# Summing expert_u's halves on ScalarE and VectorE, with eight expert dots moved beside expert_u

**Profiler page.** The page is one execution under the profiler, slowest core; times in us unless marked ns, Lnnn a source line. Parts: engine busy times, 40 slices in busy tenths (PEclk is TensorE's granted clock), DMA queues, the critical chain, the costliest instruction groups (busy, mean ns, idle before and its releaser), DMA issues.

```text
span 1651.8 us, 30034 instructions
## 1 busy us (share of the span) xinstructions
PE 1612.2 (98%) x9740; PEld 1434.1 (87%) x9740; DVE 1021.3 (62%) x2174; ACT 895.6 (54%) x1633; POOL 1110.2 (67%) x604
## 2 busy tenths in 40 slices
PE   8989999999999999999999999999999999999998
PEld 7867899999999999999999797978888786788887
DVE  6274478997788877888888578552223467432223
ACT  5565555555555554555555568245555656455454
POOL 4815778999877754332224576458888895588886
PEclk9999999999999999999999999999999999999999
DMA  6633545666655568998988452135555563255553
GB/s 223 182 103 124 184 167 191 209 210 203 213 181 172 176 228 327 321 333 308 313 319 303 147 179 92 39 109 190 191 190 178 166 203 105 101 189 193 187 195 118
DMA packets 92531, 320.72 MB, mean 194 GB/s; under 512 B 10528, under 2 KB 10528, under 8 KB 92192
## 3 DMA queue, kind: packets, MB, share of 16 engines
q1 hardware_dynamic: 82272, 284.00, 51.7%
q0 software_dynamic: 9216, 33.56, 5.3%
q10 hardware_dynamic: 960, 2.13, 0.4%
HBM read 318.04 MB, written 1.05 MB: 193 GB/s over the span
## 4 chain that ended last, share of the span: by engine, by line
PE 86%; DVE 5%; ACT 3%; DMA 2%; issue 2%; POOL 2%; ACTq 0%; SPq 0%; DVEq 0%; POOLq 0%
PE col L977 12%; PE acc L679 7%; PE acc L680 7%; PE acc L681 7%; PE col L1332 7%; PE col L981 7%; PE acc L1019 5%; PE col L1336 4%; PE acc L1023 3%; PE col L1019 3%; PE mb L1019 3%; DMA w_raw<-in_expert_v 2%; PE col L1023 1%; PE col L716 1%; PE mb L1023 1%
## 5 line engine op out<-in xcount | busy, mean ns | idle before, releaser
L2153 POOL TENSOR_TENSOR w_lo<-w_raw,w_hi 128x1024 fp32r<-128x1024 f32 (+2 forms) x394 | 932.3, 2382 | 270.6 <-ACT w_hi L1548 242.4
L1548 ACT ACTIVATE w_hi<-w_raw 128x1024 fp32r<-128x1024 f32 (+1 forms) x539 | 565.6, 1052 | 274.7 <-DMA w_raw<-in_expert_v 98.1
L977 PE MATMUL col<-hT,w_hi 128*128 128x448 f32 x1024 | 232.9, 369 | 0.0
L977 PEld LDWEIGHTS col<-hT,w_hi 128*128 128x128 f32 x1024 | 183.1, 189 | 12.3
L2947 DVE TENSOR_TENSOR w_lo<-w_raw,w_hi 128x1024 fp32r<-128x1024 f32 x128 | 156.4, 1223 | 0.2 <-ACT w_hi L1548 0.2
L3236 DVE TENSOR_REDUCE mb<-col 128x256 f32<-128x512 f32 x64 | 44.8, 700 | 180.4 <-PE col L1336 180.4
L981 PEld LDWEIGHTS col<-hT,w_lo 128*128 128x128 f32 x1024 | 133.8, 191 | 4.0
L981 PE MATMUL col<-hT,w_lo 128*128 128x224 f32 x1024 | 133.9, 273 | 0.0
L1332 PE MATMUL col<-hT,w_hi 128*128 128x512 f32 x512 | 128.9, 392 | 1.8 <-DVE hT L2451 1.8
L1019 PE MATMUL acc<-W,w_hi 128*128 128x448 f32 x512 | 127.1, 369 | 1.3 <-DVE W L2898 0.9
L2325 POOL DMA_INDIRECT expert_rows<-in_expert_v,sparse_in x32 | 46.2, 1444 | 118.2 <-DVE W L2898 62.8
(11 more groups left out here) (622 smaller groups left out, 3432.6 us busy)
## 6 DMA issues: line engine op xcount, KB each, us to landing
w_raw<-in_expert_u SPq DMA_DIRECT2D x128, 512.0 KB, 3.2
w_raw<-in_expert_v SPq DMA_DIRECT2D x128, 512.0 KB, 6.5
w_raw<-in_w_mlp SPq DMA_DIRECT2D x128, 512.0 KB, 3.2
w_raw<-in_w_in SPq DMA_DIRECT2D x24, 512.0 KB, 3.7
w_raw<-in_w_qkv_o SPq DMA_DIRECT2D x24, 512.0 KB, 3.9
w_raw<-in_w_query SPq DMA_DIRECT2D x16, 512.0 KB, 3.3
w_raw<-in_w_gate SPq DMA_DIRECT2D x16, 512.0 KB, 3.2
w_raw<-in_w_qkv_e SPq DMA_DIRECT2D x12, 512.0 KB, 4.2
```

What stands on the lines that cost most here:

```text
L977: mm(both, wh[:, k, :], hT[:, :, k, 0:DENSE], start=k == 0, stop=k == KD - 1, skip_group_check=True)
L1548: f(w_hi[:, s, 0:w], w_raw[:, s, 0:w], ACT.Copy).then_inc(sem(f"hi{s}"), 1)
L2153: g.tensor_tensor(w_lo[:, s, 0:w], w_raw[:, s, 0:w], w_hi[:, s, 0:w].bitcast(F32), ALU.subtract).then_inc(sem(f"lo{s}"), 1)
```

**Timings so far.**

| what | before |
|---|---|
| median of three runs | 1653.14 us (1652.88 to 1656.24) |
| profiled execution, its span | 1653.51 us, 1651.8 us |
| TensorE busy, granted clock | 98% of the span, 0.996 |
| VectorE, ScalarE, GpSimd busy | 62%, 54%, 67% |
| VectorE reduction of the halves, L2708, x128 | mean 632 ns; idle ahead of it 46.7 us, 40.6 for TensorE |
| VectorE low part of a weight chunk, 1024 columns, L2947 | mean 1223 ns |
| ScalarE high part of a weight chunk, 1024 columns, L1548 | mean 1052 ns |
| gate stage, 430 to 598 us of the span (168.00 us) | TensorE busy 167.06, VectorE 142.37, ScalarE 86.67, GpSimd 131.52 us; DMA share 0.55 |
| value stage, 650 to 700 us (50.00 us) | TensorE busy 49.06, VectorE 42.31 us; DMA share 0.92 |
| TensorE waiting for others, 595 to 925 us | 0.9 us for VectorE's W, 0.4 for ScalarE's W, 1.2 at the end of the stage |

**Task.**

```python
best, pos = lax.top_k(cand, PEER_TOPK)
idx = jnp.take_along_axis(cand_idx, pos, axis=-1)
g = jax.nn.softmax(best, axis=-1)
u = expert_u[idx]
act = jax.nn.gelu(jnp.einsum('td,thkd->thk', xc, u), approximate=False)
w = (g * act)
out = jnp.einsum('thk,thkd->td', w, expert_v[idx])
```

**Change tried.** The sum of the two halves is made by two engines: ScalarE copies the second half from PSUM to SBUF (col_lo), and VectorE adds it to the first half. The first eight gathers of rows of expert_u move from the value stage to steps 12, 17, ..., 47 of the gate stage, all into buffer 2. Their dots are a plain product on VectorE at steps 13, 18, ..., 48, and a row sum by ScalarE's copy with an accumulated output one step later. The gained rows (sparse_ready) are made at step 10. The 24 other dots, the gelu of the dots and the row sums are spread anew over the value stage. The split hidden state lies in its own, narrower buffer (hTe, 224 columns), which leaves room for col_lo.

```diff
-DOT_AT = [4 + 54 * j // (SLOTS - 1) for j in range(SLOTS)]
-WEIGHTS_AT = 62
-ROW_AT = [63 + 60 * j // (SLOTS - 1) for j in range(SLOTS)]
-SPARSE_GELU = 15
+EARLY = 8
+GATHER_STEP = [12 + 5 * i for i in range(EARLY)]
+DOT_STEP = [13 + 5 * i for i in range(EARLY)]
+DOT_AT = [2 + 46 * i // (SLOTS - EARLY) for i in range(SLOTS - EARLY)]
+WEIGHTS_AT = 56
+ROW_AT = [57 + 64 * j // SLOTS for j in range(SLOTS)]
+SPARSE_GELU = 14
...
-BUFFER_OF = [0, 1, 2] * 3 + [0, 1, 2, 3] * 5 + [0, 1, 4] + [3, 0, 1, 4] * (SLOTS // 4)
+BUFFER_OF = [2] * EARLY + [0, 1, 2] * 2 + [0, 1, 2, 3] * 4 + [0, 1] + [3, 4, 0, 1] * (SLOTS // 4)
...
+            def lo_half(q, r):
+                used(act, U0 + q, r)
+                f(col_lo[:, q % 2, :], col[q % 2][:, DENSE:2 * DENSE], ACT.Copy).then_inc(
+                    sem("u_half"), 1)
             def u_chunk(q, r):
                 split(U0 + q + AHEAD, r)
+                lo_half(q, r)
...
+            def product_sum(i):
+                rows_ = expert_rows[BUFFER_OF[i]]
+                act.wait_ge(sem("row_product"), i + 1)
+                f(rows_[:, :], rows_[:, :], ACT.Copy, accum_out=sparse_dot[:, i:i + 1]).then_inc(
+                    sem("tile_used"), 1)
...
                 split(U0 + HALF + s + AHEAD)
+                lo_half((HALF + s) % 4, (HALF + s) // 4)
+                if s - 1 in DOT_STEP:
+                    product_sum(DOT_STEP.index(s - 1))
...
+                    for n in range(HALF, NKEYS):
+                        rest(U0 + n % 4, n // 4)
+                        if n - HALF in GATHER_STEP:
...
+                            expert_tile(GATHER_STEP.index(n - HALF))
...
-                used(dve, U0 + n)
+                dve.wait_ge(sem("u_half"), n + 1)
...
-                v.tensor_reduce(sum_ps[n % 2],
-                                col[n % 2][:, 0:2 * DENSE].rearrange("p (a s) -> p s a", a=2),
-                                AX_X, ALU.add).then_inc(sem("u_sum"), 1)
+                v.tensor_tensor(sum_ps[n % 2], col[n % 2][:, 0:DENSE], col_lo[:, n % 2, :],
+                                ALU.add).then_inc(sem("u_sum"), 1)
...
+                if i < EARLY:
+                    v.tensor_tensor(rows_[:, :], rows_[:, :], sparse_h[:, :], ALU.mult).then_inc(
+                        sem("row_product"), 1)
+                else:
+                    v.tensor_tensor_reduce(rows_[:, :], rows_[:, :], sparse_h[:, :], 1.0, 0.0, ALU.mult,
+                                           ALU.add, sparse_dot[:, i:i + 1]).then_inc(
+                        sem("tile_used"), 1)
...
+                if s == 10:
+                    sparse_ready()
+                if s in DOT_STEP:
+                    expert_dot(DOT_STEP.index(s))
```

More of the change, by code:

```diff
@@ L297, in program @@
         hT_hi, hT_lo = hT[:, 0], hT[:, 1]
+        hTe = at("hTe", HT, [P, 2, KD, DENSE], F32R)
+        col_lo = at("col_lo", HT + 8 * KD * DENSE, [P, 2, DENSE])
         misc_at = [MISC]
@@ L976, in u_chunk @@
                 for k in range(KD):
-                    mm(both, wh[:, k, :], hT[:, :, k, 0:DENSE], start=k == 0, stop=k == KD - 1,
+                    mm(both, wh[:, k, :], hTe[:, :, k, :], start=k == 0, stop=k == KD - 1,
                        skip_group_check=True)
@@ L980, in u_chunk @@
                 for k in range(KD):
-                    m = mm(both[:, 0, :], wl[:, k, :], hT_hi[:, k, 0:DENSE], start=False,
+                    m = mm(both[:, 0, :], wl[:, k, :], hTe[:, 0, k, :], start=False,
                            stop=k == KD - 1, skip_group_check=True)
@@ L1715, in _ @@
                             act.wait_ge(sem("fullT"), k + 2)
-                        f(hT_hi[:, k, :], block_of(T_EXPERTS, k), ACT.Copy).then_inc(
+                        f(hTe[:, 0, k, :], block_of(T_EXPERTS, k)[:, 0:DENSE], ACT.Copy).then_inc(
                             sem("hT_hi"), 1)
@@ L1809, in _ @@
             split(U0 + HALF + STEPS - 1 + AHEAD)
+            lo_half((NKEYS - 1) % 4, (NKEYS - 1) // 4)
             gelu_gated(STEPS - 1)
@@ L2332, in value_stage @@
                 used(pool, U0 + NKEYS - 1)
[L2333 to L2336, removed]
+                pool.wait_ge(sem("u_sum"), NKEYS)
+                for i in range(EARLY, EARLY + 3):
+                    expert_tile(i)
+                for i in range(EARLY + 3, SLOTS):
                     expert_tile(i)
@@ L2369, in _ @@
                 if j == U0:
-                    with pool.Fori(0, NKEYS // 4) as i:
+                    with pool.Fori(0, HALF // 4) as i:
                         for q in range(4):
                             rest(U0 + q, i)
+                    for n in range(HALF, NKEYS):
+                        rest(U0 + n % 4, n // 4)
+                        if n - HALF in GATHER_STEP:
+                            if n - HALF == GATHER_STEP[0]:
+                                pool.wait_ge(sem("sparse_in"), 16 * PARTS)
+                                pool.wait_ge(sem("gained"), 1)
+                            expert_tile(GATHER_STEP.index(n - HALF))
                     j = V0
@@ L2694, in _ @@
                     dve.wait_ge(sem("hT_hi"), KD * T_EXPERTS + k + 2)
-                v.tensor_tensor(hT_lo[:, k, :], block_of(T_EXPERTS, k),
-                                hT_hi[:, k, :].bitcast(F32), ALU.subtract).then_inc(sem("hT"), 1)
+                v.tensor_tensor(hTe[:, 1, k, :], block_of(T_EXPERTS, k)[:, 0:DENSE],
+                                hTe[:, 0, k, :].bitcast(F32), ALU.subtract).then_inc(sem("hT"), 1)
             summed = [0]
@@ L2912, in expert_dot @@
                     dve.wait_ge(sem("gained"), 1)
-                v.tensor_tensor_reduce(rows_[:, :], rows_[:, :], sparse_h[:, :], 1.0, 0.0, ALU.mult,
-                                       ALU.add, sparse_dot[:, i:i + 1]).then_inc(sem("tile_used"), 1)
+                if i < EARLY:
[5 more added lines that the diff above has]
+                        sem("tile_used"), 1)
             first_hot(0)
@@ L2975, in _ @@
                 weight_lo(V0 + q + AHEAD, r)
-                if n == 0:
-                    sparse_ready()
                 if n == 1:
@@ L2984, in _ @@
                     dve.wait_ge(sem("sparse_w"), 1)
-                for i in range(SLOTS):
+                for i in range(SLOTS - EARLY):
                     if DOT_AT[i] == n:
-                        expert_dot(i)
+                        expert_dot(EARLY + i)
                 for i in range(SLOTS):
```

**Effect.** The edit cost 1.4% of the run time.

The changed kernel took 1675.26 us (median, 1673.33 to 1681.13), the kernel before 1653.01 us beside it: 1.0142 times as long, 95% interval 1.0119 to 1.0165. The profiled execution took 1676.01 us, its span is 1674.3 us. The forecast was 1657.3 us, at most 1664: the direction was right, the size was not.

What follows compares the result with a forecast made beforehand. The prediction took the gate stage beside expert_u as almost bound by TensorE, about 6.0 us a round. Its terms, 3.3 + 1.6 + 0.8 - 1.5 = 4.2 us slower, gave 1657.3 us, between 1651 and 1664.

Steps and rivals of the forecast that it cites:

- the eight products: Gate stage: products of 1.22 us fill VectorE's idle 0.54 us a round and overrun by about 0.2 each, 1.6 us slower.
- the way from a chunk's end to the next gates: Gate stage: ScalarE's copy before VectorE's addition makes some 0.73 us of 0.54, 0.19 more a round, 3.3 us over 28 rounds.
- 1.5 us back in the value stage: Value stage: eight dots and eight gathers fewer, where TensorE lost only 1 to 2 us; 1.5 us faster.
- the row sums ahead of a gate copy: Gate stage: four row sums on ScalarE (1.06 us) precede a gate copy VectorE needs, some 0.2 each, 0.8 us slower.

Runs made afterwards that it cites:

- the halves alone: The kernel before with only the halves summed by ScalarE's copy and VectorE's addition (narrower hTe included), all 32 dots in the value stage: 1658.5 us, ratio 1.0043.

**Why the prediction was wrong.**

The main cause: beside expert_u GpSimd is busy with the low part of one weight chunk after the other, 2.4 us each, and the eight new products of VectorE read both inputs from SBUF. Such a product stood until GpSimd's subtraction was over: 2.9 to 4.5 us instead of 1.22. With the product's second input a constant row in PSUM, and nothing else changed, it took 1.21 us and the kernel 1663.1 instead of 1675.3 us; with GpSimd's subtractions cut to 8 columns instead, 1.22 us and 1662.1 us. So 12 to 13 of the 22 us are this wait; by the starts of the rounds in the traces it is 12.9 us. With the halves summed as before, the same step from SBUF to PSUM was worth 17.4 us (1672.9 to 1655.5).

The stage of expert_v began 21.5 us later in all. The starts of the rounds (a round is two chunks and two sets of gates, 6.00 us before) put 12.9 us of it down to the wait for GpSimd, 2.5 us to the rest of the dots, 2.0 us to ScalarE's DMA issues, 1.9 us to slower chunks of TensorE, 1.7 us to the longer way through ScalarE and 0.3 us to its table loads.

The Trainium skill states this rule on its page "SBUF — State Buffer", section "Who interferes with whom": VectorE and GpSimd share an interface to SBUF, which is an exclusive lock, and "A DVE instruction with two SBUF inputs contends with a GpSimd instruction that reads SBUF". This case agrees: each of the eight products ended 1.08 or 1.09 us after a subtraction of GpSimd, and took 1.21 us once one input lay in PSUM.

Point by point:

- The forecast gave the eight products 1.6 us: at 1.22 us each they were to overrun VectorE's idle time by 0.2. This step failed, and it made most of the error. The 1.22 us came from low parts and dots in the value stage, where GpSimd, but for one subtraction at its start, only issues gathers; it was taken over to a stage where GpSimd subtracts for 131.5 of 168 us. In the trace a dot cost 2.1 us, 16.7 us in all, 12.9 of them the wait. Without the wait the dots did cost little: with the halves summed as before and one input in PSUM, the rounds near them lost 1.6 us, 0.2 for a dot, as forecast.
- The forecast made the way from a chunk's end to the next gates 0.19 us longer, 3.3 us over the stage. The mechanism was right: 0.70 us passed where it had been 0.54, so 0.16 more, and late rounds took 6.27 us instead of 6.10. The sum was twice too large: with the halves alone this was 1.7 us.
- Missed: ScalarE is now in the way of every sum. When it issues DMAs (3.25 us for five), the copy is late, and with it VectorE and TensorE. The two rounds behind the issues lost 0.7 and 1.3 us, and at most 0.02 us each with VectorE's reduction put back. The two table loads (1.28 us each) cost only 0.3 us together.
- Missed: a chunk of expert_u took TensorE 2.54 us instead of 2.52, from the first chunks on, 1.9 us up to the last gates. It does so in every kernel here that has the narrower buffer for the split hidden state, with ScalarE's copy and without it. The forecast had no term for it. No run changed the buffer alone, so that the buffer is the reason is likely and not shown.
- The forecast took 1.5 us back in the value stage. It was 1.8 us shorter than in the profile of the kernel before, but 1.6 us shorter also where all 32 dots stayed there. All seven other kernels took 322.0 to 322.8 us for it, and the profiled execution of the kernel before took 1653.5 us against a median of 1651.9 beside the experiments. So the profile of before was long there by about as much, and a saving by fewer dots is not shown: that the forecast's 1.5 us came out is luck.
- The forecast gave the row sums ahead of a gate copy 0.8 us. With row sums over one column four rounds were shorter by 1.6 us together: the mechanism was right, and the forecast was half of what it cost. (The medians, 1672.9 against 1675.3 us, have overlapping intervals.)

The kernel before had avoided this meeting: in its gate stage every product or comparison of VectorE took one of its two inputs from PSUM, but for two of 224 columns at its very end, and its operations with two SBUF inputs of 1,024 columns, the dots and the low parts, stood in the value stage.

**What to carry to other kernels.**

A duration measured in one stage holds in another only if the neighbours are the same. Before an elementwise operation of VectorE is moved, look which engine works beside it and where its inputs lie: beside a GpSimd that subtracts all the time, a product with both inputs in SBUF cost 3 us, and 1.2 us with one input in PSUM. And splitting an operation over two engines puts the stops of the second one on the way of the first: here the DMA issues cost 2.0 us, more than the 1.7 us of the copy's own way. Add those up, not only the copy's own duration.

**What was not expected of the hardware.**

- The wait can be longer than one instruction of GpSimd: the first product began with GpSimd in the second of three subtractions in a row (7.11 us for the three) and did not get in between the second and the third; it took 4.46 us. So a subtraction that began later went ahead of it.
- The same can be seen in a small operation that no one moved. VectorE's product of 256 columns with both inputs in SBUF, before the gate stage, took 0.42 us in the kernel before and 1.45 us in the changed one, where it now fell beside a subtraction of GpSimd (413.11 to 414.56 against 411.88 to 414.27). In the kernel before it began 0.07 us ahead of the subtraction, and the subtraction took 2.62 us where its usual is 2.39. That these are the same wait, either way round, was only read from the traces, not tried.
- ScalarE's row sum over 1,024 columns holds it for 1.05 us (496.94 to 497.99): a copy listed with 1.07 us, and a read of the accumulator with 0.21 us that overlaps its end. And DMA issues hold ScalarE for some 0.65 us each (2.65 us for four), in which it does nothing else.
